# Sample states of a state-space decoder: the turn in TensorE reads a bf16 copy loaded by a second, converting transfer

### What does this kernel compute?

```python
def step(h, inp):
    s_c, d_c = inp
    return h * d_c[..., None, None] + s_c, h

h_init = h0.astype(jnp.float32).reshape(b, G, HG, HEAD_DIM_M, D_STATE)
h_last, h_in = lax.scan(step, h_init, (st..., chunk_decay...))
y_off = jnp.einsum("bclgn,bcghpn,bcghl->bclghp", Cc, h_in, jnp.exp(a_cs))
y = (y_diag + y_off)...
return y..., h_last.reshape(b, N_HEADS_M, HEAD_DIM_M, D_STATE).astype(h0.dtype)
```

### What was edited?

Each sample state is loaded a second time, by a transfer that GpSimd issues and that converts fp32 to bf16 on the way, into one buffer `h0b`. The load for chunk `ci + 1` is issued in chunk `ci`, ahead of `seq_rows`, once TensorE has turned the copy before it; the first is issued among the clears at the start of the stage. TensorE turns this copy in eight bf16 transposes into one bank, and ScalarE copies the bank in one instruction. GpSimd's decay of the fp32 state waits for that state's own load and no longer for the turn. To make room, one of the two `rawb` buffers moves to an unused stretch of the arena, and the weight loads after chunk 12 also wait for the last `halo`.

```diff
-            rawb = [A.bf(528)[:, 0:518].rearrange("p (b t) -> p b t", b=2) for _ in range(2)]
+            rawb = [w[:, 0:518].rearrange("p (b t) -> p b t", b=2) for w in (A.bf(528), thc_[:, 0:528])]
...
+            h0b = A.bf(1024).rearrange("p (a c) -> p a c", a=8)
...
-                    take("ht", ci, 0)
-                    take("ht", ci, 1)
+                    take("ht", ci)
...
                     def turn_h0(s):
-                        pe.wait_ge(h0_in[s % 2], s)
-                        for half in range(2):
-                            wait_bank(pe, "ht", s, half)
-                            for a in range(4):
-                                i = e.transpose(out=bank("ht", s, half)[:, a * 128:(a + 1) * 128], in_=h0[s % 2][:, half * 4 + a, :], identity=idf)
-                            i.then_inc(*h0_tr.up(s, half))
+                        pe.wait_ge(h0b_in, s)
+                        pv = bbank("ht", s)[:, :].rearrange("p (a c) -> p a c", a=8)
+                        wait_bank(pe, "ht", s)
+                        for a in range(8):
+                            i = e.transpose(out=pv[:, a, :], in_=h0b[:, a, :], identity=idb)
+                        i.then_inc(*h0_tr.up(s))
...
                     def keep_h0T(s):
-                        for half in range(2):
-                            act.wait_ge(h0_tr, s, half)
-                            if s:
-                                act.wait_ge(yf_mm, s - 1)
-                            e.copy(out=h0T[:, half * 512:(half + 1) * 512], in_=bank("ht", s, half)[:, :]).then_inc(*h0T_set.up(s, half))
+                        act.wait_ge(h0_tr, s)
+                        if s:
+                            act.wait_ge(yf_mm, s - 1)
+                        e.copy(out=h0T, in_=bbank("ht", s)[:, :]).then_inc(*h0T_set.up(s))
...
+                    def load_h0b(s):
+                        if s:
+                            pool.wait_ge(h0_tr, s - 1)
+                        e.dma_start(out=h0b, in_=sssm[s].rearrange("(blk q) n -> q blk n", q=128)).then_inc(*h0b_in.up(s))
...
                     e.memset(md, 0.0).then_inc(*zeroed.up("md"))
+                    load_h0b(0)
                     e.memset(hst, 0.0).then_inc(*zeroed.up("hst"))
...
                         if pair_of(ci, 1):
                             halo(*pair_of(ci, 1))
                         if ci < 16:
+                            if ci < 15:
+                                load_h0b(ci + 1)
                             seq_rows(ci)
                             pool.wait_ge(cu_exp, "cd")
-                            pool.wait_ge(h0_tr, ci, 1)
+                            pool.wait_ge(h0_in[ci % 2], ci)
                             e.tensor_tensor(out=h0[ci % 2], in0=h0[ci % 2], in1=cdcol[:, :, ci:ci + 1].to_broadcast([128, 8, 128]), op=ALU.mult).then_inc(*h0_dec.up(ci))
                         if pair_of(ci, 2):
                             halo(*pair_of(ci, 2))
                         if ci == 12:
                             pool.wait_ge(xbc, *PR[-1])
+                            pool.wait_ge(carried, *PR[-1])
                             load_quarter(e, 0)
```

More of the change, by code:

```diff
@@ L172, in build_program @@
         diagW = abf[:, 2 * O_T:2 * O_T + 6144].rearrange("p (b i c) -> p b i c", b=12, i=4)
-        thc = [abf[:, 2 * O_T + 6144 + 512 * i:2 * O_T + 6656 + 512 * i] for i in range(2)]
+        thc_ = abf[:, 2 * O_T + 6144:2 * O_T + 7168]
         diagD = abf[:, 2 * O_T + 7168:2 * O_T + 8192].rearrange("p (b c) -> p b c", b=8)
@@ L997, in phase_B @@
             h0_in = [landed("h0_%d_in" % j, [s for s in PC if s % 2 == j]) for j in range(2)]
+            h0b_in = landed("h0b_in", PC)
             h0_out = [landed("h0_%d_out" % j, [s for s in PC if s % 2 == j]) for j in range(2)]
@@ L1049, in phase_B @@
             hbf_set = signal("hbf_set", PC)
-            h0_tr = signal("h0_turned", [(s, h) for s in PC for h in range(2)])
-            h0T_set = signal("h0T_set", [(s, h) for s in PC for h in range(2)])
+            h0_tr = signal("h0_turned", PC)
+            h0T_set = signal("h0T_set", PC)
             h0_dec = signal("h0_decayed", PC)
@@ L1298, in turn_h0 @@
                     def turn_h0(s):
-                        pe.wait_ge(h0_in[s % 2], s)
-                        for half in range(2):
-                            wait_bank(pe, "ht", s, half)
-                            for a in range(4):
-                                i = e.transpose(out=bank("ht", s, half)[:, a * 128:(a + 1) * 128], in_=h0[s % 2][:, half * 4 + a, :], identity=idf)
-                            i.then_inc(*h0_tr.up(s, half))
+                        pe.wait_ge(h0b_in, s)
[4 more added lines that the diff above has]
+                        i.then_inc(*h0_tr.up(s))
                     def sample_state(s):
-                        pe.wait_ge(h0T_set, s, 1)
+                        pe.wait_ge(h0T_set, s)
                         for blk in range(8):
```

### Where does the old version spend its time?

How to read it: one execution, slowest core, us unless ns; L and a number is a source line. 1 busy time by engine, 2 the same in 40 slices (tenths; PEclk the granted TensorE clock), 3 DMA queues, 4 the chain that set the end, 5 groups by cost and what they waited for, 6 DMA issues and landing times.

```text
span 1390.1 us, 24337 instructions; the slowest of 8 cores (1373.7 to 1390.1 us)
## 1 busy us (share of the span) xinstructions
PE 1212.4 (87%) x7923; PEld 669.7 (48%) x8044; DVE 647.6 (47%) x961; ACT 504.1 (36%) x947; POOL 460.4 (33%) x605
## 2 busy tenths in 40 slices
PE   1779898878888886669999999999999999999985
PEld 0345545656666664334444444444444444444432
DVE  2357463257676777442222226534434334343356
ACT  2244355637776676332222224521111121111243
POOL 6117402124444544212322121233232332323342
PEclk9979799979999998669999999999999999999998
DMA  9359512001222215417404116422130312303023
GB/s 196 97 99 144 89 49 87 17 24 41 76 78 77 76 43 102 86 54 114 54 0 54 46 14 184 114 47 36 26 61 1 61 24 38 61 1 61 1 106 144
DMA packets 97615, 93.40 MB, mean 67 GB/s; under 512 B 22163, under 2 KB 78867, under 8 KB 97462
## 3 DMA queue, kind: packets, MB, share of 16 engines
q0 software_dynamic: 47952, 34.11, 18.2%
q1 hardware_dynamic: 49542, 57.73, 13.8%
HBM read 103.33 MB, written 24.43 MB: 92 GB/s over the span
## 4 chain that ended last, share of the span: by engine, by line
PE 50%; issue 2%; DVE 1%; DMA 1%; ACT 1%; POOL 0%; DVEq 0%; POOLq 0%; ACTq 0%; SPq 0%
PE bank L1948 16%; PE bank L1967 16%; PE bank L1889 4%; PE bank L1899 4%; PE bank L1904 4%; PE bank L1930 3%; PE bank L1894 2%; DMA arena<-xin 1%; DVE arena L2105 1%; ACT arena L2043 0%; PE bank L1917 0%; ACT arena L2015 0%; DVE arena L2068 0%; DVE arena L2078 0%; POOL arena L1855 0%
## 5 line engine op out<-in xcount | busy, mean ns | idle before, releaser
L2105 DVE TENSOR_TENSOR arena<-arena,bank 128x512 f32<-128x512 f32 (+1 forms) x272 | 185.4, 686 | 277.6 <-PE bank L1967 275.6
L1948 PE MATMUL bank<-arena 128*128 128x512 bf16 (+1 forms) x1256 | 236.8, 343 | 11.9 <-ACT arena L2015 10.4
L1967 PE MATMUL bank<-arena 128*128 128x512 bf16 (+1 forms) x1065 | 241.0, 381 | 2.1 <-DVE arena L2105 0.8
L2134 POOL TENSOR_TENSOR arena<-arena 128x512 bf16<-128x512 bf16 (+1 forms) x160 | 141.8, 891 | 282.8 <-ACT arena L2015 282.7
L2015 ACT ACTIVATE arena<-bank 128x512 bf16<-128x512 f32 (+1 forms) x160 | 83.3, 522 | 354.6 <-PE bank L1948 351.7
L1948 PEld LDWEIGHTS bank<-arena 128*128 128x128 bf16 x1280 | 109.1, 98 | 136.6 <-issue 17.4
L1967 PEld LDWEIGHTS bank<-arena 128*128 128x128 bf16 (+1 forms) x1088 | 107.0, 99 | 128.9 <-issue 6.3
L1215 PE MATMUL bank<-arena 128*128 128x256 bf16 x768 | 94.5, 278 | 4.2 <-PEq L408 4.2
L2141 POOL TENSOR_TENSOR arena<-arena 128x512 bf16<-128x512 f32 (+1 forms) x40 | 42.7, 1077 | 147.7 <-DVE arena L2058 109.4
L1215 PEld LDWEIGHTS bank<-arena 128*128 128x128 bf16 x768 | 76.5, 100 | 21.1 <-issue 6.3
L1226 PE MATMUL bank<-arena 128*128 128x256 bf16 x384 | 53.4, 284 | 30.7 <-POOL arena L1737 22.0
(11 more groups left out here) (225 smaller groups left out, 1820.6 us busy)
## 6 DMA issues: line engine op xcount, KB each, us to landing
arena<-xin SPq DMA_DIRECT2D x32, 512.0 KB, 5.7
arena<-sssm SPq DMA_DIRECT2D x16, 512.0 KB, 5.5
nss<-arena SPq DMA_DIRECT2D x16, 512.0 KB, 4.0
arena<-w_up POOLq DMA_DIRECT2D x8, 1024.0 KB, 9.4
arena<-w_down POOLq DMA_DIRECT2D x8, 1024.0 KB, 13.6
yout<-arena SPq DMA_DIRECT2D x16, 512.0 KB, 2.6
gzd<-arena SPq DMA_DIRECT2D x16, 256.0 KB, 2.2
arena<-arena SPq DMA_DIRECT2D x256, 0.8 KB
```

Source lines behind the costliest of these rows:

```text
L1948: i = e.matmul(banks[6 + f % 2][:, 0:n], lhsT=wup[p % 2][:, kc, f * 128:(f + 1) * 128], rhs=hT[:, kc, c0:c0 + n], start=(kc == 0), stop=(k ...
L1967: i = e.matmul(banks[2 + m % 4][0:rows, :], lhsT=upT[k % 2][:, f, j0:j0 + rows], rhs=wdn[p % 2][:, f, half * 512:(half + 1) * 512], start= ...
L2105: e.tensor_tensor(out=x1[0:rows, t, hs], in0=x1[0:rows, t, hs], in1=banks[2 + m % 4][0:rows, :], op=ALU.add).then_inc(*x1_add.up(p, t, half))
L2134: e.tensor_tensor(out=upT[k % 2][:, f, 0:n], in0=rl[f % 2][:, 0:n], in1=rl[f % 2][:, 0:n], op=ALU.mult).then_inc(*up_set.up(k, f))
```

### What were the times without the change?

| what | value |
|---|---|
| time, median of 3 runs | 1385.54 us (1384.23 to 1389.23) |
| the profiled execution: its own time, and its span on the slowest core | 1391.67 us, 1390.1 us |
| spans of the 8 cores in it | 1373.7 to 1390.1 us |
| TensorE matmul busy | 1212.4 us, 87% of the span |
| VectorE busy | 647.6 us, 47% |
| ScalarE busy | 504.1 us, 36% |
| GpSimd busy | 460.4 us, 33% |
| transfers issued by GpSimd's software queue | 47,952 packets, 34.11 MB |
| transfers of the hardware queue | 49,542 packets, 57.73 MB |
| load of one sample state, 512 KB, to landing | 5.5 us (median of 16) |

### Did it help?

Change in run time: -0.24%.

| what | before | after |
|---|---|---|
| time, median of 20 runs each, side by side | 1389.17 us | 1385.11 us |
| lowest and highest of the undisturbed runs | 1383.9 to 1393.8 us | 1382.9 to 1386.6 us |
| ratio of the undisturbed runs, 95% interval | | 0.9976 (0.9966 to 0.9987) |
| spans of the 8 cores in the profiled execution | 1373.7 to 1390.1 us | 1368.2 to 1381.5 us |

The change makes the kernel 0.24% faster, some 3.3 us, where 13 us slower was forecast. The lowest times differ by 1 us, the highest by 7 us: what went away is mostly the longer times of single runs.

The account below looks back on a forecast made before the run. The prediction took a GpSimd chain to bound chunks 0 to 12 of stage B. Issues 12, clock 6 and first load 1, less 6 for the long wait, made 13 us slower: 1398 us, 8 chances in 10 for 1386 to 1415.

Parts of the forecast that it names:

- A chain through GpSimd: Stage B, chunks 0 to 12: sequence rows (1.91 us), state decay (1.90) and third halo (0.65) end each chunk; TensorE idles 1.70 us.
- Each issue of the new load: On GpSimd ahead of the sequence rows: delays the halo and TensorE some 0.95 us in 13 chunks, adding 12 us.
- Longer idle stretches cost clock: TensorE's matmuls after longer idle run at a lower clock in more chunks: 6 us added, a guess within wide bounds.
- The load at the start: The first load of the bf16 copy, at the start of the stage, adds up to 1 us.
- The long wait for the fp32 state: Beside the weight loads the turn once waited 12.5 us; about half, 6 us, saved, as the decay still needs that state.

### Why was the prediction wrong?

The forecast was 1398 us, 13 us slower; measured was 0.24% faster. **The main cause of the gain is one wait, 0 to 12.53 us long by core, behind the loop over chunks 0 to 12: in chunk 13 TensorE's turn of the sample state no longer waits for the fp32 state, whose load runs beside the first weight loads of the next stage and lands late.** With only the wait for the fp32 state put back into the changed kernel (bf16 turn, one bank and extra load kept) the time went from 0.9976 (0.9966 to 0.9987) to 1.0022 (1.0007 to 1.0038) of the kernel before, about 6 us, and chunk 13's waits came back at up to 12.83 us.

Point by point:

- *A chain through GpSimd (sequence rows, decay of the state, halo) sets the pace in chunks 0 to 12, and the turn is off it.* Right. After the change TensorE still waits 1.75 us for the third halo (1.70 before), and the convolution behind the turn still waits for ScalarE's copy. The cheaper turn and the one bank gained nothing that a run shows.
- *Each issue of the new load lengthens that chain by 0.95 us, 12 us in 13 chunks.* This is the step that failed. The issue takes 0.99 us, but the sequence rows behind it fell from 1.91 to 0.94 us. Before the change they started inside VectorE's 1.22 us decay of x, and about half of their 1.91 us was standing still for it; now the issue fills that time. From the copy ahead of it to the halo the chain takes 4.32 us, against 4.27 before: 0.05 us in place of 0.95. With the issue moved behind the halo the sequence rows went back to 1.91 us and the time stayed the same (0.9970 of the kernel before, 0.9957 to 0.9984). The prediction added a duration to a chain one of whose members was itself half a wait, and the durations of the rows hid it: 1.91 us for 64 x 256 elements stood beside 1.90 us for 128 x 1024.
- *Longer idle stretches cost clock, 6 us.* Too much. The loop over chunks 0 to 12 became 2.7 us longer in the mean of eight cores (234.5 to 237.2 us), and only some 1.4 us of that goes with the clock: of twelve chunks 9.1 instead of 8.3 were of the longer kind, in which the clock was lower. With the load alone added to the kernel before, that loop took 237.2 to 239.0 us and the whole 1.0030 (1.0011 to 1.0048) of before, so this price comes with the load and not with the turn. With the load issued behind the halo instead, the loop took 234.7 to 236.5 us.
- *The load at the start, up to 1 us.* Not seen: chunk 0's decay began no later than before, at 298.7 us in the mean of the eight cores against 300.9, and such times differ by some 2 us from one profiled execution to another.
- *The long wait for the fp32 state gives back about half, 6 us.* The size fits the 6 us of the run with the wait put back. But the reason given for only half, that VectorE works in order and must wait for the decayed fp32 state, did not bind: on the slowest core the decay still waited 3.11 us for the load, and VectorE 3.25 us for the decay, while TensorE did 6.54 us of raw rows for the sample tokens that lay behind the turn (at most the decay waited 5.55 us). On cores with the longest waits nearly all came back: the stretch from chunk 12's decay to the end of the stage fell from 86.5 us on the worst core to 75.9 to 77.6 us on all. Shorter waits had cost 1 to 3 us less than their length.

Read again with the terms mended: 0 for the issue, +2.7 us for the loop, about -6 us for the wait gives -3.3 us, and 0.24% is 3.3 us. This sum mixes a mean over cores with a time of the slowest core, its -6 us is read from measured times and not from rows, and stages that the change doesn't touch also differ by 1 to 3 us between the profiled executions, so that it closes so well is in part luck. What stays open is what makes the fp32 state land after 6.5 us on one core and 17.0 us on another. The wait goes with a longer issue of that load: before the change, and with the wait put back, SyncE's issue took 1.7 to 2.0 us on every core whose turn waited over 2 us in chunk 13, and 0.53 to 0.54 us on all the others; which follows from which isn't shown. Issuing the weight loads one chunk later in the kernel before moved the long wait to the next chunk (6.97 to 8.64 us there on the eight cores) and left the time unclear at 0.9998 (0.9975 to 1.0022); a kernel in which the two never meet wasn't tried.

### What carries over to other kernels?

Before a new instruction is added to a chain at its full length, look whether a member of that chain takes several times what its size explains; if another engine holds it up, work that is not held up can be nearly free in front of it. A wait that comes on only some cores is read over all cores: where the slowest core counts, taking it away can be worth more than its mean (4.3 us here, for some 6 us). And where a transfer meets a burst of other transfers, feeding the first engine of the chain from an earlier copy can be enough, as long as the late one is needed only behind other work.

### What did the runs show of the hardware?

GpSimd's sequence rows took 1.91 us when they started inside VectorE's `TENSOR_TENSOR` with two operands in SBUF (L1623), and 0.94 us when they started as it ended. The difference, 0.97 us, is close to what was left of VectorE's 1.22 us. The hold works the other way too: VectorE's scaling of two halves (L1663, two operands in SBUF) took 3.97 us beside GpSimd's decay in the loop, and 1.40 us in chunk 13 of the kernel before, where GpSimd was idle:

```profile
418.12 3.97 DVE L1663 SCALAR_TENSOR_TENSOR arena<-arena 128x512 bf16<-128x512 f32 x2
...
554.43 1.40 DVE L1663 SCALAR_TENSOR_TENSOR arena<-arena 128x512 bf16<-128x512 f32 x2
```

The Trainium skill's page "SBUF — State Buffer", sections "SBUF: two separate sides" and "Who interferes with whom", says that a VectorE instruction with two SBUF inputs and a GpSimd instruction that reads SBUF exclude each other for the whole instruction, and that the one that starts first goes on. The trace agrees, with the 1.91 and 0.94 us and the 3.97 and 1.40 us above.

The issue of a software-queue load was not held up there: it took 0.99 us (418.10 to 419.09) wholly inside that VectorE instruction (418.02 to 419.24), as long as the 0.99 us of a weight load's issue elsewhere (L851), and the copies landed after 4.6 us in the median. The section "Who interferes with whom" of that page of the Trainium skill says that such a VectorE instruction doesn't exclude a GpSimd instruction that only writes SBUF; that an issue is of that kind would fit, but no run here shows it by itself.

Chunks came in two lengths, 18.4 to 18.8 us and 20.0 to 20.4 us, in both kernels. The windows of two chunks of the kernel before (length, busy time of PE, PEld, DVE, ACT and POOL, granted clock, DMA share, GB/s):

```profile
379.67:398.11 18.44, 15.40 (x155) 12.16 (x158) 13.61 (x17) 13.29 (x26) 8.98 (x11) 1.00 0.28 74
436.60:456.66 20.06, 16.86 (x155) 13.46 (x158) 13.61 (x17) 13.39 (x26) 8.80 (x11) 0.91 0.25 68
```

The work is the same; in the second TensorE's granted clock was 0.91 in the mean, which is some of the time at 1.2 instead of 2.4 GHz. Of twelve chunks eight were long on six cores and nine on two before the change; after it nine or ten were long on seven cores. At 1.6 us each that is some 1.4 us in the mean of the eight cores; the rest of the loop's 2.7 us is about 0.05 us on every chunk and 0.3 us more on two chunks of each core.
